# Expert stage of a hybrid trunk: TensorE's gather for the next expert is issued at another place in the chunk order

**Trace summary.** The page is one execution under the profiler, slowest core; times in us unless marked ns, Lnnn a source line. Parts: engine busy times, 40 slices in busy tenths (PEclk is TensorE's granted clock), DMA queues, the critical chain, the costliest instruction groups (busy, mean ns, idle before and its releaser), DMA issues.

```text
span 1989.9 us, 26085 instructions
## 1 busy us (share of the span) xinstructions
PE 1882.4 (95%) x9172; PEld 1582.0 (79%) x9172; DVE 1591.9 (80%) x1923; ACT 1076.8 (54%) x1236; POOL 72.2 (4%) x108
## 2 busy tenths in 40 slices
PE   5899988999999989988999999999999999999996
PEld 4688876788877878888888888888888888888885
DVE  7985777776777555576898988989989899898996
ACT  3312132322223242334787877878778778787784
POOL 0000002010100010001000000000000000000000
PEclk9999989899999999997999999999999999999998
DMA  7422233355554413224798998989989899899992
GB/s 301 168 96 77 86 128 138 106 205 197 190 191 169 148 59 111 68 87 170 278 374 315 360 361 335 364 316 370 370 313 363 317 373 372 310 361 350 350 368 81
DMA packets 72783, 482.43 MB, mean 242 GB/s; under 512 B 8208, under 2 KB 8464, under 8 KB 19344
## 3 DMA queue, kind: packets, MB, share of 16 engines
q1 hardware_dynamic: 61200, 439.64, 58.1%
q0 software_dynamic: 11520, 41.95, 5.9%
HBM read 480.51 MB, written 1.05 MB: 242 GB/s over the span
## 4 chain that ended last, share of the span: by engine, by line
PE 88%; DVE 8%; issue 2%; ACT 1%; DMA 0%; POOL 0%; SPq 0%; DVEq 0%; ACTq 0%; POOLq 0%
PE bank L1293 20%; PE bank L1295 20%; PE bank L1294 20%; PE bank L1683 5%; PE bank L1684 5%; PE bank L1686 5%; PE bank L1435 4%; PE bank L1625 2%; DVE spill L872 1%; PE bank L1637 1%; DVE w_lo L780 1%; PE bank L1651 1%; DVE arena L789 1%; DVE arena L872 1%; DVE raw L872 1%
## 5 line engine op out<-in xcount | busy, mean ns | idle before, releaser
L789 DVE TENSOR_TENSOR w_lo<-raw,w_hi 128x1024 fp32r<-128x1024 f32 x452 | 543.8, 1223 | 61.4 <-ACT w_hi L526 41.1
L526 ACT ACTIVATE w_hi<-raw 128x1024 fp32r<-128x1024 f32 x452 | 473.6, 1062 | 98.2 <-PE bank L1295 74.0
L1293 PE MATMUL bank<-w_hi,u_hi 128*128 128x512 f32 x1008 | 402.5, 399 | 3.2 <-DVE u_lo L789 1.5
L1295 PE MATMUL bank<-w_hi,u_lo 128*128 128x512 f32 x1008 | 393.4, 390 | 0.0
L1294 PE MATMUL bank<-w_lo,u_hi 128*128 128x512 f32 x1008 | 392.5, 389 | 0.0
L1293 PE MATMUL bank<-u_hi,w_hi 128*128 128x512 f32 (+1 forms) x912 | 349.2, 383 | 27.9 <-DVE w_lo L780 15.3
L1294 PE MATMUL bank<-u_lo,w_hi 128*128 128x512 f32 (+1 forms) x912 | 345.2, 378 | 0.0
L1295 PE MATMUL bank<-u_hi,w_lo 128*128 128x512 f32 (+1 forms) x912 | 344.7, 378 | 0.0
L789 DVE TENSOR_TENSOR w_lo<-arena,w_hi 128x1024 fp32r<-128x1024 f32 x224 | 272.2, 1224 | 13.7 <-ACT w_hi L526 2.0
L526 ACT ACTIVATE w_hi<-arena 128x1024 fp32r<-128x1024 f32 x224 | 237.9, 1062 | 70.4 <-PE bank L1686 51.6
L513 ACT ACTIVATE w_hi<-raw 128x1024 fp32r<-128x1024 f32 x130 | 136.3, 1056 | 199.7 <-PE bank L1295 182.7
(11 more groups left out here) (167 smaller groups left out, 1789.7 us busy)
## 6 DMA issues: line engine op xcount, KB each, us to landing
raw<-in_ms SPq DMA_DIRECT2D x226, 1024.0 KB, 6.3
arena<-in_ms SPq DMA_DIRECT2D x112, 1024.0 KB, 6.4
raw<-in_ws SPq DMA_DIRECT2D x68, 1024.0 KB, 4.8
raw<-in_ada_t POOLq DMA_DIRECT2D x72, 512.0 KB, 3.7
arena<-in_ada_t SPq DMA_DIRECT2D x6, 1024.0 KB, 20.8
arena<-in_ada_t POOLq DMA_DIRECT2D x8, 512.0 KB, 6.4
h<-in_xt SPq DMA_DIRECT2D x2, 1024.0 KB, 9.1
raw<-in_cb SPq DMA_DIRECT2D x1, 1024.0 KB, 5.1
```

Source lines behind the costliest of these rows:

```text
L526: nc.scalar.activation(w_hi[:, (S0["moe"] + s) % NS, :], half_of(m_slot(n % NRM), s % 2, 0), ACT.Copy).then_inc(hi_done, 1)
L789: return nc.vector.tensor_tensor(out, a, b, op)
L1293: mm(out, lh, rh, start=start, stop=False)
L1295: return mm(out, ll, rh, start=False, stop=stop)
```

**Old kernel.**

| | us |
|---|---|
| median of 3 executions | 1992.29 (1987.47 to 1996.73) |
| profiled execution | 1991.7 |
| span in its trace | 1989.9 |
| PE busy in the span | 1882.4 (95%) |
| DVE busy | 1591.9 (80%) |
| ACT busy | 1076.8 (54%) |
| DMA issue of a 1 MB expert unit to landing, median | 6.3 |

**Reference program.**

```python
def moe_swiglu(h, w_router, wg, wu, wd):
    logits = jnp.einsum('bld,de->ble', h, w_router)
    top_logits, top_idx = lax.top_k(logits, TOP_K)
    top_w = jax.nn.softmax(top_logits, axis=-1)
    combine = jnp.einsum('blk,blke->ble', top_w, jax.nn.one_hot(top_idx, N_EXPERTS))
    out = jnp.zeros(h.shape)
    for e in range(N_EXPERTS):
        out = out + combine[..., e:e + 1] * ((silu(h @ wg[e]) * (h @ wu[e])) @ wd[e])
    return out
```

**Patch.** PE issues `gather(it + 1)` behind `hidden_tr(FC - 1)`, ahead of the wait for `ht_l`, where it issued it ahead of the down products of chunk FC - 2 = 5. In `M_EVENTS` the copies of the gathered tile on ScalarE and VectorE move with it, from behind the last up sub-block to behind those of the last transposed tile.

```diff
                 elif kind == "u":
-                    ev += [("up", c_)] + [("gather", 0)] * (c_ == FC - 1)
+                    ev += [("up", c_)]
                 elif c_ == FC - 2:
-                    ev += [("ht", FC - 1)]
+                    ev += [("ht", FC - 1), ("gather", 0)]
...
-                        if b == 0 and kind == "d" and c == FC - 2:
-                            gather(it + 1)
                         if b == 0 and kind == "d":
                             if c == FC - 1:
                                 hidden_tr(c)
+                                gather(it + 1)
                             pe.wait_ge(ht_l, it * FC + (c + 1))
```

**After the run.** The edit saved 0.77% of the run time.

| | before | after |
|---|---|---|
| median of 6 executions, us | 1992.7 (1987.47 to 1996.73) | 1977.65 (1972.76 to 1980.44) |
| ratio, 95% interval | | 0.9923 [0.9904, 0.9941] |
| profiled execution, span, us | 1991.7, 1989.9 | 1972.76, 1971.0 |
| period of one expert in the trace, us | 126.65 | 124.86 |
| PE waits ahead of a down product, us in the stage | 11.9 | none |

The period is the distance between the starts of one pair of transposes that occurs once per expert (L1663), averaged over the seven distances from the first expert to the last: (1850.54 - 963.98) / 7 before, (1833.38 - 959.35) / 7 after. It doesn't depend on what the kernel does ahead of the expert stage.

A forecast was written before the change was run, and what follows sets the result against it. The prediction took TensorE (PE) to set the pace in the expert stage. Its sum was 1992.3 - 11.9 = 1980.4 us; it forecast 1980.5 us, 1975 to 1987 for 8 in 10, with chance 0.68 of faster by over 0.5%.

The forecast's parts named there:

- PE sets the pace in the expert stage, at full clock: Expert stage: PE is busy 988.09 of 1,000 us, at a granted clock of 1.00 (2.4 GHz).
- the gather is long enough to cover the wait: Last chunk of each expert: 3.74 us of gather products, put behind the transposes, outlast PE's 1.49 us wait.
- the copies of the gathered tile don't hold up the weights: Last chunk: ScalarE and VectorE pass hidden and gather copies before converting the fourth weight sub-block; no new PE wait expected.
- a margin of 1.08 us: Before the change, the fourth weight sub-block's low half was ready 1.08 us before PE came to it; this should hold.
- The prediction's way to slower: Both copy groups run in a row after the gather; PE waits 2.5 us in 8 experts, 20 us, giving 2000; chance 0.03.
- the gathered tile is there in time for the next expert: End of each expert: tile ready some 2 us after the gather, with four sub-blocks (5.4 us) still to run.
- 8 x 1.49 = 11.9 us: Before the last chunk's first down product: PE's whole 1.49 us wait goes in each of 8 experts, saving 11.9 us.

**Why the prediction was right, and one term too small.**

The main cause: in each of the 8 experts PE stood still, for 1.49 us by the profile, before the first down product of the last chunk, until ScalarE and VectorE had copied the four tiles that it had just transposed, and the gather, which needs none of this, now runs in that time. The period of one expert fell from 126.65 to 124.86 us. With the transposes moved earlier instead and the gather left in its old place, the same gain was measured (ratio 0.9927 against 0.9923). With the gather late but ahead of the transposes, no gain clear of noise was left (0.999, interval 0.9979 to 1.0002; period 126.63 us).

- That PE sets the pace in the expert stage, at full clock: right. Its busy time rose from 148.51 us (147.02 where two of the waits fall in) to 150.00 in each stretch of 150 us, and the period of an expert fell by as much as PE's stream got shorter.
- That the gather is long enough to cover the wait: right, with room. With only half of it behind the transposes, 1.70 us of work, the wait was gone too, and the period the same (124.88 us against 124.86).
- That the copies of the gathered tile don't hold up the weights: right. The prediction took a margin of 1.08 us for the last of the four weight sub-blocks from the kernel before; after the change it was 1.09 us (ready at 1317.10, wanted at 1318.19). With these copies moved alone, and PE's order left as it was, the period was 126.63 us against 126.65, so their place neither costs nor gives there. The prediction's way to slower was that the copies run in a row and PE then waits 2.5 us in each expert for a conversion, a figure that it took from no row. After the change the copies did not run in a row (ScalarE starts them at 1310.71, 1312.50 and 1314.28 us). With the copies moved alone they did, and the sub-block was ready 1.90 us before PE came to it; PE had started that chunk late there, by its wait.
- That the gathered tile is there in time for the next expert: right, 3.95 us early (1315.60 against 1319.55).
- The size, "8 x 1.49 = 11.9 us": too small. The period fell by 1.79 us, 14.3 us for 8 experts; the medians differ by 15.05 us. The forecast time was 1980.5 us, the measured one 1977.65, in the range of 1975 to 1987. The mis-sized term is 1.49 us as the cost of a wait. The profile counts idle time from the end of the transposes' row, 0.60 us after their start. But the next work of PE need not wait for that end: after the same four transposes in mid-stream a product starts 0.35 us after their start, and the gather starts 0.43 us after it (1310.08 to 1310.51). Before, the step from transposes to product was 2.09 us; now it costs 0.43 beside the gather, 1.66 less and not 1.49. The other 0.12 us are in the down products of chunks 5 and 6, which the prediction put at nothing: they take 11.12 us before (1316.35 to 1321.89 and 1323.98 to 1329.56) and 11.00 after (1304.63 to 1310.08 and 1314.00 to 1319.55). 0.09 of it is chunk 5, which now follows up products directly. 1.66 + 0.12 gives 1.78 of the 1.79 us.

Rows of the kernel before, of transposes in mid-stream with the product behind them, and of ScalarE's copy of the last transposed tile, whose transposes started at 1321.89 us:

```profile
1306.95 0.60 PE L1651 MATMUL bank<-cst,arena 128*128 128x128 f32 x4
1307.30 0.47 PE L1293 MATMUL bank<-w_hi,u_hi 128*128 128x512 f32 x1
...
1322.52 0.60 ACT L751 ACTIVATE u_hi<-bank 128x512 fp32r<-128x512 f32 x1 [0.74 <-PE bank L1651]
```

So a copy that reads the transposes' result starts 0.63 us after them, and a product that doesn't read it 0.35 us after them. The end of the transposes overlaps with the next work of PE; only work that needs their result waits for all of them.

The Trainium skill says on this, in "Perfetto Trace Analysis", section "Tensor Engine Instruction (MATMUL, LD_WEIGHTS)", that the end which the profiler reports for a TensorE instruction is estimated from its size, not observed. No run here shows when the transposes really end; the 0.60 us of their row fits the 0.63 us after which the copy starts.

What is not from the change: the profiled executions differ by 18.9 us, of which 4.6 had come about before the expert stage (its first marker stands at 963.98 us before and at 959.35 after). The granted clock of the first 959 us was 0.96 and 0.97 there, on instructions that are the same. Such shifts also occur between kernels with equal periods, 959.35 to 964.22 us over the six traces, and scatter the times by a few us. That the difference of the medians lies 0.7 us above the 14.3 of the traces is within it.

**What to carry to other kernels.**

Where one engine sets the pace and still idles for a copy of its own result, look in its instruction order for work that depends on nothing near, and put it right behind the instruction whose result is being copied; ahead of it the same work gave nothing here. The amount needs only to reach the length of the wait: half of the gather did as much as the whole. That a large independent block could cover several waits in pieces follows from this, but no run here tried it. Moving the producing instruction earlier in the stream gave the same as moving work behind it. For TensorE, size the gain by the distance between instruction starts (here 2.09 us against 0.43 with work following at once), not by the idle time in the profile, which begins at the end of the row before and leaves out that the next work could have started ahead of it.

**What the runs showed of the hardware.**

Work on TensorE that is interrupted by another kind of product costs a little at each seam, which the prediction had not counted: a block of four down sub-blocks took 5.43 to 5.45 us when it followed products of the same shape, and 5.53 to 5.59 us behind a gather or a wait. The extra 0.1 us is seen between the first product's start and the second's in the case shown: 0.32 us behind the gather (1314.00 to 1314.32), 0.23 in stream (1304.63 to 1304.86).

ScalarE and VectorE have idle time of their own in this stage that costs nothing. With the gather's copies delayed they stood idle for 3.89 and 3.35 us, from within the gather until PE had used the sub-block behind it and so freed a place in the weight ring, and the period did not move (126.63 us against 126.65).
